# A decoder layer's first two memory tiles: products ordered by kind, the norm's squares between them

## The diff under test

TensorE does the first two key tiles together: rounded by rounded for both, then the sum of squares, then rounded weight by the memory's remainder, then the weight's remainder. The memory's rounded part and its remainder are signalled apart. ScalarE loads one table ahead of everything, and makes the memory's factor ahead of the squares of x. The histories' load on GpSimd waits for the second signal, as before for the only one.

```diff
--- before.py
+++ after.py
@@ -574,14 +574,32 @@
                                    start=(k == 0), stop=(k == n_tiles - 1))
                 full(mm, name)
 
+            first_banks = [next_proj(("mk", c)) for c in range(2)]
+
+            def first_products(c, w, x, start=False, stop=False):
+                for k in range(KT):
+                    mm = pe.matmul(first_banks[c][:, 0:MEM], w_split(("mem", 0), c)[w][:, k, :], MN_SPLIT[x][:, k, :],
+                                   start=(start and k == 0), stop=(stop and k == KT - 1))
+                return mm
+
             pe.wait_ge(sem("mem_normed"), 1)
+            for c in range(2):
+                pe.wait_ge(sem(f"high_ready{c}"), 1)
+                first_products(c, 0, 0, start=True)
+            pe.wait_ge(sem("tables_in"), 16)
+            pe.wait_ge(sem("mem_squared"), 1)
+            squares("ss_mem", 4, MSQ, 0, KT, MEM)
+            pe.wait_ge(sem("mem_normed"), 2)
+            for c in range(2):
+                first_products(c, 0, 1)
+            for c in range(2):
+                pe.wait_ge(*low_made(split_number["mem", 0], c))
+                full(first_products(c, 1, 0, stop=True), ("mk", c))
+                split_use[("mem", 0), c] = ("mk", c)
             for i in range(4):
-                for c in range(2):
-                    split_tile(("mk", 2 * i + c), c, MN_SPLIT, MEM, ("mem", i))
-                if i == 0:
-                    pe.wait_ge(sem("tables_in"), 16)
-                    pe.wait_ge(sem("mem_squared"), 1)
-                    squares("ss_mem", 4, MSQ, 0, KT, MEM)
+                if i:
+                    for c in range(2):
+                        split_tile(("mk", 2 * i + c), c, MN_SPLIT, MEM, ("mem", i))
                 if i == 1:
                     pe.wait_ge(sem("x_squared"), 1)
                     squares("ss_x", 3, XSQ, 0, KT, T)
@@ -1329,7 +1347,7 @@
 
         @block.gpsimd
         def _(pool):
-            pool.wait_ge(sem("mem_normed"), 1)
+            pool.wait_ge(sem("mem_normed"), 2)
             pool.wait_ge(sem("mem_squared"), 1)
             pool.dma_start(HIST, ins["histT"]).then_inc(sem("hist_in"), 16)
             for i in range(4):
@@ -1445,12 +1463,13 @@
                     a.activation(like_raw(w_split(name, c)[0], name), raw_half(name, c), ACT.Copy).then_inc(sem(f"high_ready{c}"), 1)
                     halves_made[0] += 1
 
+            a.preload_act_table_set("natural_log_exp_and_others")
             act.wait_ge(sem("mem_in"), 16)
             a.activation(MSQ, MT, ACT.Square).then_inc(sem("mem_squared"), 1)
             highs(4)
+            rstd("ss_mem", TQ[:, 0:MEM], D_MODEL, MEM)
             act.wait_ge(sem("x_in"), 16)
             a.activation(XSQ, XT, ACT.Square).then_inc(sem("x_squared"), 1)
-            rstd("ss_mem", TQ[:, 0:MEM], D_MODEL, MEM, True)
             for j in range(8):
                 wait_filled(act, ("mk", j))
                 highs(j + 5)
@@ -1766,9 +1785,8 @@
             for k in range(KT):
                 last = v.tensor_scalar(MN[:, k, :], MT[:, k, :], vec("gmem", k, k + 1), None, ALU.mult)
             link(last)
-            link(v.tensor_copy(m_high[:, :], apart["HN"][:, 0:KT * MEM]))
-            low_part(v, m_low[:, :], apart["HN"][:, 0:KT * MEM], m_high[:, :]).then_inc(sem("mem_normed"), 1)
-            dve.wait_ge(sem("mem_normed"), 1)
+            done(dve, v.tensor_copy(m_high[:, :], apart["HN"][:, 0:KT * MEM]), "mem_normed")
+            done(dve, low_part(v, m_low[:, :], apart["HN"][:, 0:KT * MEM], m_high[:, :]), "mem_normed")
 
             def low(h):
                 m, c = h // 2, h % 2
```

## What the kernel has to compute

```python
def rms_norm(x, g):
    y = x * lax.rsqrt(jnp.mean(x * x, axis=-1, keepdims=True) + EPS)
    return y * g

def mem_kv(mem, lw):                  # mem (1, 256, 1024), w_mem_kv (1024, 2048)
    kv = jnp.einsum('bmd,de->bme', rms_norm(mem, lw['mem_norm_g']), lw['w_mem_kv'])
    kv = kv.reshape(b, M, 2, MEM_HEADS, MEM_HEAD_DIM)
    return rms_norm(kv[:, :, 0], lw['mem_k_norm_g']), kv[:, :, 1]
```

## The kernel as it stood

| what | before |
|---|---|
| median of three runs | 872.03 us |
| the profiled execution's own time | 872.86 us |
| its span | 870.7 us |
| TensorE (PE) busy | 789.0 us, 91% |
| VectorE (DVE) busy | 505.8 us, 58% |
| ScalarE (ACT) busy | 314.8 us, 36% |
| granted TensorE clock over the span, in 40 slices of tenths | 9999999999999999899999999999979999889879 |

### Profiler output for the unedited kernel

One profiled execution on the slowest core, in us unless ns is written; L12 is line 12 of the kernel. 1 busy time (PEld: TensorE's weight loads), 2 busy tenths in 40 slices (PEclk: granted clock), 3 DMA queues, 4 the chain that ended last, 5 costly groups with the idle time before them and its releaser, 6 DMA issues.

```text
span 870.7 us, 14468 instructions
## 1 busy us (share of the span) xinstructions
PE 789.0 (91%) x6020; PEld 635.9 (73%) x6020; DVE 505.8 (58%) x915; ACT 314.8 (36%) x618; POOL 37.3 (4%) x50
## 2 busy tenths in 40 slices
PE   3899999999899998899998899999979999776966
PEld 3899999899777786567775699998966555333422
DVE  4362889675598628797958564766552333213303
ACT  4444445355334335454364574344421111000000
POOL 0000000000100010111111000000000000000000
PEclk9999999999999999899999999999979999889879
DMA  9335455275535438788989866764976999999993
GB/s 376 126 106 216 170 193 193 69 277 174 180 148 178 139 134 290 250 281 282 330 298 382 292 231 250 280 240 174 365 311 239 420 421 420 422 420 420 421 416 126
DMA packets 36404, 232.03 MB, mean 266 GB/s; under 512 B 3920, under 2 KB 4200, under 8 KB 12384
## 3 DMA queue, kind: packets, MB, share of 16 engines
q1 hardware_dynamic: 28512, 199.56, 59.0%
q0 software_dynamic: 7824, 31.51, 11.2%
HBM read 216.72 MB, written 15.37 MB: 267 GB/s over the span
## 4 chain that ended last, share of the span: by engine, by line
PE 56%; DVE 16%; SPq 14%; DMA 8%; ACT 3%; issue 2%; POOL 0%; DVEq 0%; ACTq 0%; POOLq 0%
PE bank L564 15%; SPq L1234 14%; PE bank L936 13%; PE bank L552 8%; DMA M<-in_w_exp_down 3%; PE bank L603 3%; PE bank L573 2%; PE bank L1074 2%; DVE at_r L235 2%; DMA W<-in_w_in 2%; DVE M L1943 1%; PE bank L1093 1%; PE bank L636 1%; DMA out_p_ssm<-M 1%; PE bank L1037 1%
## 5 line engine op out<-in xcount | busy, mean ns | idle before, releaser
L235 DVE TENSOR_TENSOR at_r<-W,at_r 128x1024 fp32r<-128x1024 f32 x100 | 121.4, 1224 | 95.7 <-ACT at_r L1445 63.7
L552 PE MATMUL bank<-HN,W 128*128 128x264 f32 x640 | 155.9, 399 | 3.8 <-DMA W<-in_w_in 3.8
L552 PEld LDWEIGHTS bank<-HN,W 128*128 128x128 f32 x640 | 123.8, 196 | 29.9 <-DMA W<-in_w_in 4.8
L564 PE MATMUL bank<-at_r,at_r 128*128 128x264 f32 (+1 forms) x1152 | 141.5, 284 | 2.2 <-DVE M L1782 2.2
L564 PEld LDWEIGHTS bank<-at_r,at_r 128*128 128x128 f32 x1152 | 140.1, 188 | 3.0 <-DVE at_r L235 2.4
L936 PE MATMUL bank<-at_r,at_r 128*128 128x264 f32 x960 | 120.5, 287 | 5.3 <-DVE at_r L235 5.3
L936 PEld LDWEIGHTS bank<-at_r,at_r 128*128 128x128 f32 x960 | 118.9, 190 | 6.0 <-DVE at_r L235 6.0
L1421 ACT ACTIVATE M<-bank 128x264 f32<-128x264 f32 (+4 forms) x110 | 43.1, 407 | 166.6 <-PE bank L552 87.3
L1074 PE MATMUL bank<-M,W 128*32 128x256 f32 x1024 | 68.8, 428 | 23.4 <-DMA M<-in_w_exp_up 21.2
L1074 PEld LDWEIGHTS bank<-M,W 128*32 128x32 f32 x1024 | 35.0, 123 | 52.7 <-DMA M<-in_w_exp_up 21.6
L1445 ACT ACTIVATE at_r<-W 128x1024 fp32r<-128x1024 f32 x60 | 62.4, 1053 | 17.2 <-PE bank L564 13.2
(11 more groups left out here) (357 smaller groups left out, 982.3 us busy)
## 6 DMA issues: line engine op xcount, KB each, us to landing
W<-in_w_in SPq DMA_DIRECT2D x42, 1024.0 KB, 5.0
M<-in_w_exp_gate SPq DMA_DIRECT2D x32, 1024.0 KB, 25.5
M<-in_w_exp_up SPq DMA_DIRECT2D x32, 1024.0 KB, 25.6
M<-in_w_exp_down SPq DMA_DIRECT2D x28, 1024.0 KB, 26.1
W<-in_w_mem_kv SPq DMA_DIRECT2D x8, 1024.0 KB, 7.2
M<-in_mem_kT SPq DMA_DIRECT2D x8, 1024.0 KB, 6.3
M<-in_state_ssm POOLq DMA_DIRECT2D x8, 1024.0 KB, 9.0
out_s_ssm<-M POOLq DMA_DIRECT2D x8, 1024.0 KB, 7.4
```

The source lines that it names most:

```text
L235: return eng.tensor_tensor(low, x, high.bitcast(F32), ALU.subtract)
L552: mm = pe.matmul(bank[:, 0:n], w[:, k, P * c:P * (c + 1)], x[:, k, 0:n], start=(k == 0), stop=(k == KT - 1))
L564: mm = pe.matmul(bank[:, 0:n], w[:, k, :], x_[:, k, 0:n], start=(k + i == 0), stop=(k == KT - 1 and i == 2))
```

## On the chip

The edit saved 0.55% of the run time.

The change makes the kernel faster: 868.14 us median of 20 runs (866.12 to 871.7) against 873.44 us for the kernel before in 20 runs (868.99 to 876.06). The ratio is 0.9945, with a 95% interval of 0.9933 to 0.9957, so about 5.3 us less in the medians. The profiled execution after has a span of 867.2 us.

A forecast was written before the change was run, and what follows sets the result against it. The prediction took the kernel around the change to be bound by TensorE. An earlier start (3.7 us) and a removed stop (2.2 us) gave 5.9 us; 5.5 us off 872.0 gave 866.5 us, range 863.5 to 870.5.

The forecast's parts named there:

- The earlier start: TensorE's first matmul was to begin at about 9.85 us instead of 13.52, ending its first block 3.7 us earlier.
- The block's length: The 48 products (8.22 us) and the squares (about 3.6 us) on TensorE were to stay 11.7 us together, without a stop.
- The stop ahead of the fourth tile: TensorE's wait of 2.21 us before 30.24 us was to go, with the first bank empty at about 23.5 us.
- three causes for the stop's end: Squares ending at about 17.6 us, the table loaded already and x's square behind the factor were to remove the 2.2 us.
- The shift reaches the end: Later waits run through TensorE and expert loads start on its signals, so 5.5 us of 5.9 should reach the end.
- the two gains: TensorE's earlier start (3.7 us) and the removed stop ahead of the fourth tile (2.2 us), 5.9 us together.
- A worse clock: Late in the kernel, a slower granted clock could cost 5 to 6 us per slice; two slices give about 877 us.
- the 0.5% at which the prediction divided its chances: Whole kernel: faster by over 0.5% had chance 0.62, within 0.5% 0.33, slower 0.05.

## Review

### Why the prediction was right, and where a step of it was not

**Main cause.** TensorE is given work that is ready while it would still wait for remainders, and the sum of squares comes before the first two tiles end. Its first matmul moved from 13.52 to 10.11 us, the stop of 2.21 us ahead of the fourth tile went, and the first value tile (the work behind the eight key tiles) began 5.87 us earlier (42.90 against 48.77 us). With TensorE's new order alone (and the two signals for the memory's parts that it needs), and ScalarE's program as before, the kernel took 867.73 us; with ScalarE's new order alone it took 873.65 us, where the kernel before took 873.50 us.

**The earlier start (3.7 us forecast): right, 3.4 us.** Forecast was a start at 9.85 us, as soon as the rounded memory and the first rounded weight half are there. It was 10.11: the first weight chunk let ScalarE begin at 8.91 instead of 8.82 us, and 0.13 us or so passed before the matmul. With the sum of squares put behind the products again, so that of TensorE's two gains only this one was left, the kernel took 870.45 us, about 3.0 us less than before.

**The block's length (11.7 us forecast unchanged): right as a sum.** From the first matmul to the end of the two tiles and the squares the chain of waits has 25.21 - 13.52 = 11.69 us before and 21.77 - 10.11 = 11.66 us after. The two terms of the sum did not stay as they were: the 48 products took 3.75 + 3.79 = 7.54 us in the chain, against 8.22 us before, and the squares 4.12 us against 3.47 us. The first matmuls are slow in both kernels, and the squares now seem to take a part of that. The slow beginning moved along with the start: before, the 48 products took 171 ns each on average; after, the first 16 products took 3.75 us, 234 ns each, while 48 matmuls of the same shape took 5.69 us in the chain a little later, 119 ns each. The granted clock's row reads 1.00 in both stretches, so it doesn't show this, and the cause stays open. The Trainium skill, "TensorE: Matmul & The Clock Gate", Part 1, says that the array starts at 1.2 GHz after idle time and goes to 2.4 GHz once it has been busy. By that rule the durations here agree (234 is about twice 119); the clock's row does not.

**The stop ahead of the fourth tile (2.2 us forecast to go): right in the size, wrong in part of the reason.** This stop arose because the fourth tile wants a bank that VectorE empties with the norm's factor. The bank was forecast empty at 23.5 us and was at 23.66. But the prediction named three causes for the stop's end: the earlier end of the squares, the table loaded already, and x's squares behind the factor. The first alone does it. With only ScalarE's order put back the stop stayed away and the value tiles started at 42.38 us. With ScalarE's order alone the stop grew to 2.75 us: it saves a load of 1.28 us there and puts 1.97 us of squares in its place, which had cost nothing where they were. With the table loaded early but the squares summed last, the stop was 2.79 us. The Trainium skill, "ScalarE: Activation LUTs", section "What ACT_TABLE_LOAD costs", gives about 1283 ns for the load itself, and the trace agrees with 1.28 us.

**The shift reaches the end (5.5 us forecast): right, 5.3 us in the medians.** The 5.9 us that the two gains were to give together met the 5.87 us at the value tiles partly by luck: the start gained 0.3 us less than forecast, and the work behind it about as much more. Between the value tiles and the end the matmuls, transfers and expert loads follow on each other's signals. In the two profiled executions the lead did not stay the same: it was 5.87 us at the value tiles, 4.29 us behind the long run of projections of x, 6.10 us at 365 us, 4.65 us at 481 us, 4.12 us ahead of the first expert matmuls and 2.40 us behind them, and the two spans differ by 3.5 us. Two of the larger losses came where the execution after had a granted clock of 0.66 at the first expert matmuls, where the one before had 1.00 (5.37 against 3.66 us), and 0.95 against 1.00 at the beginning of the projections of x. A worse clock is what the prediction named for a slower end, though only for late in the kernel; it took part of the gain in one execution and did not turn the medians. At the first expert matmuls it isn't tied to the earlier start: the same first expert matmuls took 3.66 us with TensorE's new order alone, and 5.45 us with ScalarE's new order alone, which brought nothing forward.

**The time itself.** Forecast was 866.5 us and measured 868.14, inside the range of 863.5 to 870.5. Most of the difference is in the starting point: the prediction took its 5.5 us off 872.0, the median of three runs, and the kernel before has 873.44 us over 20 runs. The gain is 0.55%, with an interval of 0.43% to 0.67%, so whether it is over the 0.5% at which the prediction divided its chances isn't settled.

### What to carry to other kernels

When the busiest engine starts late, list what each of its first instructions waits for one by one, and let it begin with those whose inputs are there; a reduction that feeds a later factor belongs as early as its inputs allow. Ask for each moved piece whether it stood in idle time: ScalarE's squares of x cost nothing while it waited for the sum that the factor needs; moved behind the factor, with TensorE's order as before, they put 1.97 us ahead of the work that TensorE waited for. Moving only the sum of squares ahead of whole tiles brought the first value tile to within 0.31 us of the finer split in one execution each, so try the plain move first. Its median of 870.03 us in six runs, against 868.14 us for the split, leaves open whether the split adds something.

### What had not been expected

A stop of nearly the same length had different prices. With the sum of squares put behind all three kinds of products, TensorE stopped for 2.79 us and the next tile took 4.25 us at a granted clock of 0.68 over 27.2 to 31.4 us: it was still 1.00 up to 28 us, when TensorE was at work again, and 0.50 (1.2 GHz) from 29 to 32 us. With the kernel before and only ScalarE's new order it stopped for 2.75 us, and the same tile took 3.08 us, with a granted clock of 1.00:

```profile
30.70:33.80 3.10, 3.08 (x25) 3.10 (x26) 2.80 (x4) 0.10 (x1) 0.00 (x0) 1.00 0.36 74
```

So a removed stop can be worth more than its own length (here 4.25 - 3.08 = 1.17 us more in one execution). Why the clock fell after the one and not the other stays open.
